# The samples' states multiplied by their decay on GpSimd as they land, one VectorE add per sample behind it

## The diff under test

GpSimd issues the load of sample b as before, then waits until it has landed and multiplies the whole slot in place by the decay, spread over the 128 state columns. For b = 0 it also waits for the decays to have been copied. Only behind that come its wait for the new state of sample b-1 and the store of it. VectorE waits for the multiplied state and adds the outer product with one operation of 128 x 1024 in place of eight of 128 x 128.

```diff
@@ GpSimd
                     pool.dma_start(sring[:, s], state[b]).then_inc(s_in[s], 16)
+                    if b == 0:
+                        pool.wait_ge(sem["spread_copied"], l + 1)
+                    pool.wait_ge(s_in[s], 16 * (l * B // 2 + b // 2 + 1))
+                    pool.tensor_tensor(sring[:, s], sring[:, s], bc(spx[:, :, b], 2, [P, KT, NS]), ALU.mult) \
+                        .then_inc(sem["samp_decayed"], 1)
                     if b >= 1:
                         pool.wait_ge(sem["s_new"], l * B + b)
                         pool.dma_start(new[b - 1], sring[:, 1 - s]).then_inc(s_out[1 - s], 16)
@@ VectorE
                     dve.wait_ge(sem["outer_ready"], l * B + b + 1)
-                    dve.wait_ge(s_in[s], 16 * (l * B // 2 + b // 2 + 1))
-                    for k in range(KT):
-                        ins = dve.scalar_tensor_tensor(out=Sb[:, k, :], in0=Sb[:, k, :], scalar=spx[:, k, b:b + 1],
-                                                       in1=sprod[s][:, k, :], op0=ALU.mult, op1=ALU.add)
-                    ins.then_inc(sem["s_new"], 1)
+                    dve.wait_ge(sem["samp_decayed"], l * B + b + 1)
+                    dve.tensor_tensor(Sb, Sb, sprod[s], ALU.add).then_inc(sem["s_new"], 1)
```

More of the change, by code:

```diff
@@ L24 @@
 st_turned st_copied st_out
-bc_turned bc_zero bc_ready bc_spread dtx_ready outer_ready samp_scaled s_in0 s_in1 s_new s_out0 s_out1 samp_used samp_done
+bc_turned bc_zero bc_ready bc_spread dtx_ready outer_ready samp_scaled s_in0 s_in1 s_new s_out0 s_out1 samp_used samp_decayed samp_done
 gate_sq gate_folded gate_ssq gate_root
```

## What the kernel has to compute

```python
# sample group: L = 1 token, chunk length 1, h0 = state_ssm[l]
cum = jnp.cumsum(dtc * ar, axis=1)
y_st = jnp.einsum('btgn,bgrpn->btgrp', cc, h) * jnp.exp(cum)[..., None]
last = cum[:, -1]
w_end = jnp.exp(last[:, None] - cum) * dtc
h_new = h * jnp.exp(last)[..., None, None] + jnp.einsum('bsgn,bsgr,bsgrp->bgrpn', bc, w_end, xc)
...
x = x + g1 * rmsnorm(merged @ W['w_o'][l], W['mix_post_g'][l])
```

## Baseline

| | before |
|---|---|
| time, median of 3 runs | 1935.07 us (1928.68 to 1935.45) |
| time of the profiled execution | 1933.27 us |
| its span in the profile | 1931.3 us |
| busy: TensorE, VectorE, ScalarE, GpSimd | 91%, 69%, 53%, 3% of the span |
| in 212 to 270 us (samples of layer 0): TensorE, VectorE, ScalarE, GpSimd busy | 48.43, 51.59, 37.73, 12.52 us of 58.00 |
| in 823 to 881 us (samples of layer 1): the same | 47.83, 51.99, 36.93, 12.93 us of 58.00 |
| DMA in these two stretches | 0.82 of the engines' time, 262 and 260 GB/s |

### Profiler output for the unedited kernel

The page is one execution under the profiler, slowest core; times in us unless marked ns, Lnnn a source line. Parts: engine busy times, 40 slices in busy tenths (PEclk is TensorE's granted clock), DMA queues, the critical chain, the costliest instruction groups (busy, mean ns, idle before and its releaser), DMA issues.

```text
span 1931.3 us, 33779 instructions
## 1 busy us (share of the span) xinstructions
PE 1759.4 (91%) x13192; PEld 1633.3 (85%) x13192; DVE 1339.8 (69%) x1664; ACT 1028.1 (53%) x1045; POOL 65.4 (3%) x102
## 2 busy tenths in 40 slices
PE   6999979769999789997795899999999999999995
PEld 4888978758899779997695899989898989899993
DVE  3356776754344546785756688878887889788884
ACT  2344733333333335573332676767676777777771
POOL 4000110000000000020000000000000000000000
PEclk8999998879999989997896899999999999999997
DMA  9797652347886426473230999999999999999980
GB/s 278 251 287 242 204 165 85 101 131 242 280 283 205 144 85 210 133 251 99 66 121 8 344 350 347 355 297 348 346 351 310 330 350 346 338 316 353 344 315 23
DMA packets 379497, 465.06 MB, mean 241 GB/s; under 512 B 10403, under 2 KB 351603, under 8 KB 379378
## 3 DMA queue, kind: packets, MB, share of 16 engines
q1 hardware_dynamic: 372370, 441.65, 69.9%
q0 software_dynamic: 6720, 20.86, 3.5%
q10 hardware_dynamic: 304, 1.08, 0.2%
HBM read 452.84 MB, written 10.92 MB: 240 GB/s over the span
## 4 chain that ended last, share of the span: by engine, by line
PE 80%; DVE 10%; DMA 4%; ACT 4%; issue 2%; POOL 0%; SPq 0%; ACTq 0%; DVEq 0%; POOLq 0%
PE psum L403 9%; PE psum L414 9%; PE psum L408 9%; PE psum L1120 9%; PE psum L1125 9%; PE psum L1122 9%; PE psum L1144 4%; PE psum L1148 4%; PE psum L1145 4%; PE psum L721 2%; PE psum L443 2%; DMA out_ssm_s_dram<-ce 1%; PE psum L1079 1%; PE psum L1096 1%; DMA ce<-in_state_ssm_dram 1%
## 5 line engine op out<-in xcount | busy, mean ns | idle before, releaser
L369 DVE TENSOR_TENSOR wlo<-raw,whi 128x2048 fp32r<-128x2048 f32 x220 | 503.9, 2291 | 113.2 <-ACT whi L364 113.0
L364 ACT ACTIVATE whi<-raw 128x2048 fp32r<-128x2048 f32 x220 | 420.3, 1912 | 35.6 <-PE psum L1148 30.1
L347 DVE TENSOR_TENSOR wlo<-raw,whi 128x2048 fp32r<-128x2048 f32 x112 | 256.7, 2292 | 243.0 <-ACT whi L342 242.5
L403 PE MATMUL psum<-xhi,whi 128*128 128x264 f32 x1584 | 235.2, 303 | 38.9 <-ACT xhi L1206 37.5
L403 PEld LDWEIGHTS psum<-xhi,whi 128*128 128x128 f32 x1584 | 214.2, 201 | 61.3 <-issue 48.1
L342 ACT ACTIVATE whi<-raw 128x2048 fp32r<-128x2048 f32 x112 | 214.9, 1919 | 89.0 <-PE psum L414 64.6
L408 PE MATMUL psum<-xlo,whi 128*128 128x264 f32 x1584 | 214.6, 290 | 0.0
L414 PE MATMUL psum<-xhi,wlo 128*128 128x264 f32 x1584 | 211.2, 286 | 0.0
L408 PEld LDWEIGHTS psum<-xlo,whi 128*128 128x128 f32 x1584 | 205.9, 195 | 0.0
L1120 PE MATMUL psum<-whi,hghi 128*128 128x256 f32 x1408 | 202.2, 286 | 3.0 <-issue 2.1
L414 PEld LDWEIGHTS psum<-xhi,wlo 128*128 128x128 f32 x1584 | 198.0, 188 | 0.1
(11 more groups left out here) (354 smaller groups left out, 1902.8 us busy)
## 6 DMA issues: line engine op xcount, KB each, us to landing
raw<-in_exp_wd_dram SPq DMA_DIRECT2D x76, 1024.0 KB, 5.0
raw<-in_exp_wg_dram SPq DMA_DIRECT2D x72, 1024.0 KB, 6.7
raw<-in_exp_wu_dram SPq DMA_DIRECT2D x72, 1024.0 KB, 6.8
raw<-in_w_in_dram SPq DMA_DIRECT2D x52, 1024.0 KB, 5.4
raw<-in_w_mod_dram SPq DMA_DIRECT2D x17, 1024.0 KB, 5.5
hf<-in_exp_wu_dram SPq DMA_DIRECT2D x16, 1024.0 KB, 6.6
hf<-in_exp_wg_dram SPq DMA_DIRECT2D x16, 1024.0 KB, 6.5
hf<-in_exp_wd_dram SPq DMA_DIRECT2D x12, 1024.0 KB, 4.9
```

The costliest lines, as they stand in the source:

```text
L347: dve.tensor_tensor(wlo[slot], raw[slot], whi[slot].bitcast(F32), ALU.subtract) \
L364: act.activation(whi[j % R3], raw6[slot], ACT.Copy).then_inc(sem["hi_ready"], 1)
L369: dve.tensor_tensor(wlo[j % R3], raw6[slot], whi[j % R3].bitcast(F32), ALU.subtract) \
L403: pe.matmul(out, whi[slot][:, k, j * P:(j + 1) * P], hi(k), start=first and k == 0, stop=False)
```

## A guess before measuring

The ring of two states was taken to bound both stretches with samples; store, load and product in one chain give 12.7 us a sample, 46 us over two layers, plus 4 us for TensorE's clock: 1985 us, range 1968 to 2008.

## Timing with the edit

Change in run time: +2.0%.

| | before | changed |
|---|---|---|
| time, median of 5 runs each | 1933.03 us | 1970.67 us (1968.79 to 1977.52) |
| ratio to before | | 1.020, 95% interval 1.0183 to 1.0218 |
| span of the profiled execution | 1931.3 us | 1967.2 us |
| VectorE busy | 1339.8 us | 1326.9 us |
| GpSimd busy | 65.4 us | 97.2 us |

The change made the kernel 37.6 us slower. VectorE does 12.9 us less and GpSimd 31.8 us more, and neither sum is the difference.

What follows compares the result with a forecast made beforehand.

Steps and rivals of the forecast that it cites:

- this mechanism: GpSimd's queue: the store of sample b-1 stands behind sample b's landing and product, and sample b+1's load waits for that store.
- the prediction's other side: Landing waits fall in GpSimd's idle time, ring keeps 7.5 us a sample: 1931 us; chance of within 0.5% 0.04.
- Two slots in one round before, one chain after: Ring of states: two samples shared one round of store, load and VectorE; now one serial chain per sample, without overlap.
- The terms of the period: One sample's chain in the ring: store 4.5 us, load 5.5, product on GpSimd 2.2, gaps 0.5, together 12.7 us.
- the separate 0.5: Gaps between store, load and product in each sample's chain: 0.5 us of the 12.7 us period.
- The lateness of a layer: Layer 0's last new state at 291.7 us against 268.3, spatial gating 23 us late; layer 1 alike, 46 us in all.
- The clock: TensorE, waiting between blocks, gets some clock back late: 4 us more.
- The sum: Whole kernel: 46 us for both layers and 4 us for TensorE's clock give 1985 us.
- The forecast gain of 1 us a sample: VectorE's sample update: eight operations of 2.20 us become one of about 1.22, 1 us a sample.

## Review

### Why the prediction of a slower kernel was right, and where its size was off

**The main cause.** GpSimd issues the stores in order with everything else that it does. The change put the wait for the landing of sample b and its product ahead of the store of sample b-1, and the load of sample b+1 needs that store done. With the store put back ahead of the product, and all else of the change kept, the kernel took 1935.58 us instead of 1970.67: the order is 35.1 of the 37.6 us. From the other side, the kernel before with nothing added but the wait for the landing ahead of the store took 1961.26 us, 28.1 us more than the 1933.14 us without it. The prediction named this mechanism, and both runs show it. The wait alone also rules out the prediction's other side, that the waits fall in time in which GpSimd idled anyway and the kernel comes out at 1931 us.

**Two slots in one round before, one chain after.** It said that the slots' transfers ran beside each other before and would no longer do so. In the changed kernel's chain of waits store, load and product alternate, with 0.28 us from a store's landing to the load (once 0.67) and 0.07 us from the load's landing to the product. From the second store to the seventh, five periods, a sample took 12.0 us in the first layer (223.08 to 283.04) and 12.3 us in the second (850.89 to 912.25), against 7.9 and 8.1 us for the same stores before (221.45 to 260.91, 831.65 to 872.21).

**The terms of the period.** Forecast were 12.7 us: 4.5 store, 5.5 load, 2.2 product and 0.5 gaps. Measured were 12.0 us in the first layer: 4.7 from a store's issue to the load's, 5.5 from there to the product, 1.9 from the product to the next store. The transfers came to 10.1 us in place of 10.0 with the gaps of 0.28 and 0.07 us already in them, so the separate 0.5 was counted twice. The product was 0.3 too long, an estimate from a memset of 0.95 us:

```profile
L690 POOL TENSOR_TENSOR ce<-ce,spx x16: 1904/1912/2483, 174.3 to 910.4; 128x1024 f32<-128x1024 f32 x16
L1735 DVE TENSOR_TENSOR ce<-ce,xdw x16: 1219/1226/1226, 209.7 to 912.4; 128x1024 f32<-128x1024 f32 x16
```

This is the view of the state's tile in the changed kernel (minimum, median and maximum in ns, first and last start). The product took 1.91 us, VectorE's add of the same size 1.23. The Trainium skill, GPSIMD Engine Reference, "Performance versus the Vector engine", states 4497 ns for an addition of two tensors with 2048 elements per partition; half of that, an estimate from the page, is 2.2 us, and the measured 1.91 us decides here.

**The lateness of a layer.** Forecast were 23 us, measured 19.2 and 19.9, by the stages from the first sample's operation to TensorE's turning of the spatial weights, the start of the spatial gating (57.4 and 57.8 us before, 76.6 and 77.7 after). In the first layer five periods of 0.7 us too much are 3.5 of the 3.8 us missed, in the second five of 0.4 us are 2.1 of the 3.1 us.

**The clock.** The prediction added 4 us for a lower clock of TensorE behind its waits, with no row for that price. The granted clock did fall while TensorE waited: its mean over the stages, a mixture of its two levels of 1.2 and 2.4 GHz, was 0.98 and 0.95 of full speed before, 0.85 and 0.84 after, and TensorE was busy for 52.6 and 52.3 us in place of 47.6 for the same work. But the end of the stage was set by the ring, and TensorE still waited 11.9 us ahead of the turning in the first layer. Between the stages nothing was lost (552.8 us before, 551.5 after), and behind the second 1.2 us were (1050.5 us to the end before, 1051.6 after), less than that stretch differs between kernels alike in it (1046.0 us with the store ahead of the product). This step failed: no run shows the 4 us, and what there is comes to about 1 us or nothing.

**The sum.** Stages of 46 us in place of 39, the clock's 4 in place of 1 and the start of 1935 in place of 1933 are 11.6 of the 14.3 us between the forecast 1985 and the measured 1970.67. The rest lies in front of the stages and between them, where the changed kernel's profiled execution was 3.1 and 1.3 us quicker.

**VectorE.** The forecast gain of 1 us a sample is right (2.19 to 1.23 us). Alone, with the decay left out, it made the kernel 5.5 us faster. In the changed order most of it is lost in waits: VectorE waited up to 9.7 us for one product (ahead of its add at 865.99). With the store ahead of the product the kernel took 1935.58 us, 8.0 us more than with the add alone and 2.4 us more than the kernel before. That last difference is small but clear of noise (ratio 1.002, interval 1.0005 to 1.0034). So even in the better order the product on GpSimd costs more than the shorter operation on VectorE gives back.

**What stays open.** The sum by parts isn't additive to the microsecond. The wait alone made the stages 31.6 us longer (73.5 and 73.3 us) and the kernel 28.1 us, and from a store's issue to the next load's it took 0.9 us longer than in the changed kernel. The runs don't say why.

### What to carry to other kernels

A wait that is put into a queue delays all that is behind it, and it is of no use that the engine idled there. Before putting a wait for b ahead of the release of b-1, follow what that release frees: with a ring of two slots it was the load of b+1, and one wait turned 7.9 us a sample into 11.2, the wait with the product into 12.0. Issue what frees a buffer first, then wait for the next one's data.

### What the runs showed of the hardware

GpSimd's product doesn't run beside VectorE's subtraction of two tensors. In the kernel with the store ahead of the product, eight of the 16 products met one and took 2.03 to 4.21 us; in the changed one, which waited for transfers most of the time, only two did. GpSimd's timeline, and VectorE's:

```profile
860.44 4.07 POOL L693 TENSOR_TENSOR ce<-ce,spx 128x1024 f32<-128x1024 f32 x1 [2.89 <-DMA ce<-in_state_ssm_dram]
...
880.03 1.91 POOL L693 TENSOR_TENSOR ce<-ce,spx 128x1024 f32<-128x1024 f32 x1 [3.10 <-DMA ce<-in_state_ssm_dram]
```

```profile
860.44 2.29 DVE L347 TENSOR_TENSOR wlo<-raw,whi 128x2048 fp32r<-128x2048 f32 x1
864.61 1.23 DVE L1735 TENSOR_TENSOR ce<-ce,xdw 128x1024 f32<-128x1024 f32 x1 [1.88 <-POOL ce L693]
```

The product that began with the subtraction took 4.07 us, one without a neighbour 1.91. It ended at 864.51, 1.78 us after the subtraction's end at 862.73; the others that met one ended 1.76 to 1.78 us behind it too (225.86 against 224.09, 252.36 against 250.58). The subtractions kept their 2.29 us in these. It also goes the other way round. Twice the product was well under way when a subtraction began, and then it was the subtraction that took longer, 2.65 us, while the product took 1.93 and 1.94 (GpSimd's timeline, and VectorE's):

```profile
214.86 1.94 POOL L693 TENSOR_TENSOR ce<-ce,spx 128x1024 f32<-128x1024 f32 x1
```

```profile
216.31 2.65 DVE L347 TENSOR_TENSOR wlo<-raw,whi 128x2048 fp32r<-128x2048 f32 x1 [0.86 <-ACT whi L342]
```

That is waiting and not sharing, by the one that came second. Where the two begin almost together, the recorded starts don't tell which that is: two products waited although their record began 0.06 and 0.15 us ahead of the subtraction's. The Trainium skill, SBUF — State Buffer, "Who interferes with whom", says that a VectorE instruction with two inputs in SBUF contends with a GpSimd instruction that reads SBUF, that this contention is an exclusive lock, and that the order of issue decides who blocks; these rows agree with it (4.07 us against 1.91, and 2.65 against 2.29). It is a side effect here: in the changed kernel itself 14 of the 16 products took 1.90 to 1.92 us. In the kernel with the store ahead the products lost 3.7 us by it in the first layer and 6.0 in the second, and its stages were 3.2 and 2.0 us longer than before, so the two don't follow each other. Whether it accounts for the 2.4 us by which that kernel stays behind the one before was not tried.
